# One conditioning slab in four of the lead summed by TensorE instead of VectorE, and loaded first of its four

## The diff under test

Of each pair's four slabs the fourth (the second block of shift) is no longer summed by VectorE. It is stored turned, so that TensorE can sum it with 16 matmuls of 128x128 weights and one moving column into one column of the eighth PSUM bank. These 16 matmuls stand in TensorE's program behind the first tile of the pair ahead (for the first pair: behind the turning of `X`). VectorE adds the bias from PSUM. The fourth slab is loaded first of the four, and all four of a pair's loads wait for the whole pair two before.

```diff
+LEAD_ORDER = (3, 0, 1, 2)
...
             def load_lead(a):
                 buf = a % LEAD_BUFS
                 if a >= LEAD_BUFS:
-                    sp.wait_ge(mod_done, a - LEAD_BUFS + 1)
+                    sp.wait_ge(mod_done, LEAD_MODS * (a // LEAD_MODS - 1))
...
             for pr in range(PAIRS):
-                for i in range(LEAD_MODS):
+                for i in LEAD_ORDER:
                     load_lead(LEAD_MODS * pr + i)
-                    if pr == 0 and i == 0:
+                    if pr == 0 and i == LEAD_ORDER[0]:
                         sp.dma_start(X[:], x_rows).then_inc(x_loaded, 16)
                         sp.dma_start(gl_w, w_gl).then_inc(gl_loaded, 16)
                 for i in range(LEAD_TILES):
...
             for pr in range(PAIRS + 1):
-                for i in range(LEAD_MODS):
+                for i in range(LEAD_MODS - 1):
                     if pr < PAIRS:
                         lead_mod(LEAD_MODS * pr + i)
                     if pr and i == 0:
                         lead_h(pr - 1)
-                    if pr and i < LEAD_TILES:
+                    if pr:
                         lead_tile(LEAD_TILES * (pr - 1) + i)
                 if pr < PAIRS:
-                    a, kts = LEAD_MODS * pr, slice(2 * pr, 2 * pr + 2)
-                    dve.wait_ge(mod_done, LEAD_MODS * (pr + 1))
-                    nc.vector.scalar_tensor_tensor(coef[:, 0, kts], mod_t[:, a:a + 2], 1.0, mod_bt[:, a:a + 2], ALU.add, ALU.add)
-                    nc.vector.tensor_tensor(coef[:, 1, kts], mod_t[:, a + 2:a + 4], mod_bt[:, a + 2:a + 4], ALU.add).then_inc(lead_coef, 1)
+                    a, kt = LEAD_MODS * pr, 2 * pr
+                    dve.wait_ge(mod_done, LEAD_MODS * pr + LEAD_MODS - 1)
+                    dve.wait_ge(lead_shift, pr + 1)
+                    nc.vector.scalar_tensor_tensor(coef[:, 0, kt:kt + 2], mod_t[:, a:a + 2], 1.0, mod_bt[:, a:a + 2], ALU.add, ALU.add)
+                    nc.vector.tensor_tensor(coef[:, 1, kt:kt + 1], mod_t[:, a + 2:a + 3], mod_bt[:, a + 2:a + 3], ALU.add).then_inc(mod_done, 1)
+                    nc.vector.tensor_tensor(coef[:, 1, kt + 1:kt + 2], ps[:, 7, pr:pr + 1], mod_bt[:, a + 3:a + 4], ALU.add).then_inc(lead_coef, 1)
...
+            def second_shift(pr):
+                a = LEAD_MODS * pr + LEAD_ORDER[0]
+                slab = lead_bufs[a % LEAD_BUFS]
+                pe.wait_ge(lead_loaded[a % LEAD_BUFS], 16 * (a // LEAD_BUFS + 1))
+                for kt in range(KT):
+                    last = mm(ps[:, 7, pr:pr + 1], slab[:, kt * P:(kt + 1) * P], c_col[:, 0, kt:kt + 1], start=kt == 0, stop=kt == KT - 1)
+                last.then_inc(lead_shift, 1)
+
             pe.wait_ge(xt_copied, PAIRS)
+            second_shift(0)
             pe.wait_ge(gl_loaded, 16)
             for pr in range(PAIRS):
...
                     stripe_tile(t, pr, None, slot=t % RING, bank=bank)
+                    if i == 0 and pr + 1 < PAIRS:
+                        second_shift(pr + 1)
```

More of the change, by code:

```diff
@@ L191, in build_kernel @@
         xt_copied, lead_coef, gl_done = sem("xt_copied"), sem("lead_coef"), sem("gl_done")
+        lead_shift = sem("lead_shift")
         hi_ready, lo_ready, tile_used, mod_done = sem("hi_ready"), sem("lo_ready"), sem("tile_used"), sem("mod_done")
@@ L1570, in _layout @@
     wa, ba = ada_w[0][:, :2 * D].T.reshape(2, PAIRS, 2, P, D)[::-1], ada_b[0][:2 * D].reshape(2, PAIRS, 2, P)[::-1]
-    mods, mod_b = [wa.transpose(1, 0, 2, 3, 4).reshape(LEAD, P, D)], [_cols(ba.transpose(1, 0, 2, 3).reshape(-1))]
+    lead_mods = wa.transpose(1, 0, 2, 3, 4).reshape(LEAD, P, D)
+    second = lead_mods[LEAD_ORDER[0]::LEAD_MODS]
+    lead_mods[LEAD_ORDER[0]::LEAD_MODS] = second.reshape(PAIRS, P, KT, P).transpose(0, 3, 2, 1).reshape(PAIRS, P, D).copy()
+    mods, mod_b = [lead_mods], [_cols(ba.transpose(1, 0, 2, 3).reshape(-1))]
     for name in MODS[2:]:
```

## What the kernel has to compute

```python
cs = jax.nn.silu(c)
mod = (cs @ ada_w[l] + ada_b[l])[:, None, :]
sh_a, sc_a, g_a, sh_m, sc_m, g_m = jnp.split(mod, N_MOD, axis=-1)
h = x * (1.0 + sc_a) + sh_a
y = gla_mixer(h, gla_w_in[l], ...)          # begins with  proj = h @ w_in
```

## Baseline

| what | value |
|---|---|
| time, median of 3 executions | 2312.42 us (2311.45 to 2313.75) |
| the profiled execution's own time, and its span | 2312.92 us, 2311.2 us |
| busy share of the span: TensorE, VectorE, ScalarE | 97%, 76%, 49% |
| share of the 16 DMA engines and GB/s, 20 to 30 us | 1.01, 415 |
| the same, 70 to 80 us | 1.00, 411 |
| the same, 90 to 100 us | 0.93, 374 |
| the same, 100 to 110 us | 0.96, 383 |
| the same, 120 to 130 us | 0.81, 320 |
| TensorE busy in 50 to 60 us, 80 to 90 us and 130 to 140 us | 6.49, 4.12 and 10.00 of 10 us |

### Profiler output for the unedited kernel

How to read it: one execution, slowest core, us unless ns; L and a number is a source line. 1 busy time by engine, 2 the same in 40 slices (tenths; PEclk the granted TensorE clock), 3 DMA queues, 4 the chain that set the end, 5 groups by cost and what they waited for, 6 DMA issues and landing times.

```text
span 2311.2 us, 30460 instructions
## 1 busy us (share of the span) xinstructions
PE 2245.3 (97%) x10180; PEld 1843.0 (80%) x10180; DVE 1755.2 (76%) x1709; ACT 1139.2 (49%) x1413; POOL 18.7 (1%) x42
## 2 busy tenths in 40 slices
PE   5799999999999999999999999999999999999997
PEld 3578878788888888888888878888888888888886
DVE  6989778888888888898877876787766445556656
ACT  3354455364444454444565555545444445444442
POOL 1000000000000000000000000000000000000000
PEclk8899999999999999999999999999999999999999
DMA  9979988859999999979759766783887555666563
GB/s 386 397 301 356 374 329 336 311 201 364 364 374 368 366 372 359 333 251 361 293 194 339 286 213 228 305 328 130 296 293 263 182 187 179 235 195 194 192 228 127
DMA packets 146393, 658.13 MB, mean 285 GB/s; under 512 B 16528, under 2 KB 16848, under 8 KB 115712
## 3 DMA queue, kind: packets, MB, share of 16 engines
q1 hardware_dynamic: 144000, 642.05, 75.8%
q0 software_dynamic: 2304, 14.92, 1.6%
HBM read 654.77 MB, written 2.13 MB: 284 GB/s over the span
## 4 chain that ended last, share of the span: by engine, by line
PE 89%; DVE 5%; DMA 3%; issue 2%; ACT 1%; SPq 0%; DVEq 0%; ACTq 0%
PE ps L1178 28%; PE ps L1179 28%; PE ps L1182 28%; DMA R<-in_mods 2%; PE ps L1271 2%; DVE w_lo L770 1%; DVE mod_w L775 1%; DMA raw<-in_tiles 1%; DMA mod_w<-in_mods 1%; PE ps L1284 1%; PE ps L1368 0%; PE ps L1383 0%; DVE R L775 0%; PE ps L1225 0%; ACT h_hi L473 0%
## 5 line engine op out<-in xcount | busy, mean ns | idle before, releaser
L770 DVE TENSOR_TENSOR w_lo<-raw,w_hi 128x1024 fp32r<-128x1024 f32 x756 | 919.3, 1223 | 481.7 <-ACT w_hi L383 431.8
L1178 PE MATMUL ps<-w_hi,h_hi 128*128 128x512 f32 x3024 | 1192.6, 394 | 0.0
L383 ACT ACTIVATE w_hi<-raw 128x1024 fp32r<-128x1024 f32 x756 | 798.0, 1060 | 790.7 <-PE ps L1182 607.9
L1179 PE MATMUL ps<-w_hi,h_lo 128*128 128x512 f32 x3024 | 1181.4, 391 | 0.0
L1182 PE MATMUL ps<-w_lo,h_hi 128*128 128x512 f32 x3024 | 816.6, 390 | 2.8 <-DVE w_lo L770 2.8
L1178 PEld LDWEIGHTS ps<-w_hi,h_hi 128*128 128x128 f32 x3024 | 570.8, 189 | 125.2 <-issue 6.1
L1182 PEld LDWEIGHTS ps<-w_lo,h_hi 128*128 128x128 f32 x3024 | 568.0, 188 | 123.8 <-DVE w_lo L770 4.8
L1179 PEld LDWEIGHTS ps<-w_hi,h_lo 128*128 128x128 f32 x3024 | 570.8, 189 | 116.8 <-issue 1.0
L775 DVE SCALAR_TENSOR_TENSOR mod_w<-mod_w,cs 128x2048 f32<-128x2048 f32 x200 | 457.2, 2286 | 24.3 <-DMA mod_w<-in_mods 16.4
L1078 DVE TENSOR_TENSOR h_lo<-R,h_hi 128x512 fp32r<-128x512 f32 x128 | 87.8, 686 | 7.0 <-ACT h_hi L672 7.0
L429 ACT ACTIVATE S<-ps,b1t 128x256 f32<-128x256 f32 x128 | 50.3, 476 | 66.3 <-PE ps L1271 66.3
(11 more groups left out here) (162 smaller groups left out, 731.7 us busy)
## 6 DMA issues: line engine op xcount, KB each, us to landing
raw<-in_tiles SPq DMA_DIRECT2D x756, 512.0 KB, 4.5
mod_w<-in_mods SPq DMA_DIRECT2D x200, 1024.0 KB, 7.3
R<-in_mods SPq DMA_DIRECT2D x16, 1024.0 KB, 10.6
R<-in_ln_rows POOLq DMA_DIRECT2D x8, 1024.0 KB, 8.5
R<-in_tiles SPq DMA_DIRECT2D x12, 512.0 KB, 6.7
G<-in_mods SPq DMA_DIRECT2D x4, 1024.0 KB, 11.1
S<-in_mods SPq DMA_DIRECT2D x4, 1024.0 KB, 13.0
G<-g_rows POOLq DMA_DIRECT2D x4, 1024.0 KB, 7.4
```

Of the source, the lines that this page charges most:

```text
L383: nc.scalar.activation(w_hi[:, slot, :], raw[:, slot, :], ACT.Copy).then_inc(hi_ready, 1)
L770: nc.vector.tensor_tensor(w_lo[:, slot, :], raw[:, slot, :], w_hi[:, slot, :].bitcast(F32), ALU.subtract)\
L1178: mm(dst, h_hi[:, kt, toks], w_hi[:, slot, c], start=start, stop=False, skip_group_check=more)
L1179: return mm(dst, h_lo[:, kt, toks], w_hi[:, slot, c], start=False, stop=False, skip_group_check=more)
```

## Forecast, written ahead of the run

The prediction took the lead to be bound by a loop of VectorE and slab loads: six longer loops, 11 us, plus 2.6 for the first pairs, about 14 us in all, giving 2326 us, 2309 to 2337 in 8 of 10 cases.

## Measured

Change in run time: +0.69%.

The changed kernel takes 2329.09 us (2326.32 to 2331.58) beside 2313.09 us for the kernel before in the same runs: ratio 1.0069, 95% interval 1.0057 to 1.0081, so 16.0 us slower. The profiled span grew from 2311.2 to 2327.3 us.

A forecast was written before the change was run, and what follows sets the result against it.

The forecast's parts named there:

- the loop of the loads: In the lead, the slab VectorE wants first becomes second in the queue: a loop grows from 14.5 to 16.4 us.
- The forecast's sum, 14 us: Over the lead, six loops give 11 us and the first pairs 2.6; saved VectorE time and TensorE's weight loads about cancel.
- Backlog of 0.7 us that vanishes, and 2.6 us for 1 MB: In each loop's landing, 0.7 us of queued loads comes off and 2.6 us for 1 MB at 400 GB/s is added.
- VectorE's relief is not in the loop: In the lead, the removed 2.28 us sum stood behind the low part releasing the loads; VectorE's 7.4 us in-loop stays.
- its opposite: In the lead, loads stay queued deep enough, DMA stays full, VectorE finishes some 4 us earlier: 2308 us; no separate chance.
- The end of the lead: At the last pair, the shorter sum gives back 2.3 us; TensorE's 16 weight loads, 4.6 us, delay it about as much.
- TensorE waits in the lead, so its work is free but for the end: In the lead TensorE waits, so VectorE, the loads and their order set its length; TensorE's matmuls count only at the end.

## Looking back

### Why the prediction was right, and where it was not

The change made the kernel 16.0 us slower (2329.09 beside 2313.09 us) because it lengthened two things that each set the pace of the lead, the first 140 us, in which eight pairs of blocks are worked off one after the other. One is the loop of the loads: a pair's first slab lands, VectorE sums it and works on to the low part that frees a buffer, the loads of the next pair are issued, and the next first slab lands. It went from 14.5 to 16.6 us a pair; with the load order alone changed it took 15.85 us and the kernel was 11.9 us slower. The other is TensorE's own work, 15.6 us a pair; with the 16 matmuls alone added the kernel was 9.0 us slower. The forecast was 2326 us and named the first as the whole cause; it holds, but the second was missed.

That the number came within 3 us is partly luck. The forecast's sum, 14 us, is all load order, since it sets TensorE's matmuls off against VectorE's saved time; but the order alone costs 11.9 us. With one of the 16 matmuls left the change costs 10.1 us, so 5.9 of the 16.0 us come with the matmuls, and they filled the gap.

| kernel | slab for TensorE loaded | matmuls a pair | against before |
|---|---|---|---|
| the change | first | 16 | +16.0 us |
| the change, slabs issued ahead of the last tile of the pair before | first | 16 | +13.0 us |
| the change with one matmul | first | 1 | +10.1 us |
| the kernel before with the load order alone | first | none | +11.9 us |
| the change with the load order put back | last | 16 | +10.0 us |
| the kernel before with the matmuls alone | last | 16, nothing waits for them | +9.0 us |
| the change with the load order put back and one matmul | last | 1 | -3.9 us |

- *The loop of the loads.* Forecast: the slab that VectorE wants first stands second in the queue, so a loop grows from 14.5 to 16.4 us. Measured: 16.6 us in the changed kernel, 15.85 us with the order alone, 16.05 us with the order and one matmul. This step was right, and the order alone, with no matmul added, makes the kernel 11.9 us slower.
- *Backlog of 0.7 us that vanishes, and 2.6 us for 1 MB.* Their sum, 1.9 us a loop, lies between the 1.4 us of the order alone and the 2.1 us of the changed kernel. With the order alone, 0.5 us of the 1.4 is the issue of one more slab in front, which the forecast didn't name, and 0.9 a longer landing (7.6 us on average, 6.7 before). The landings before reached 7.5 us, not 6.9, and the fourth slab landed about 2.4 us after the third, not 1.9, since each median counts from its own issue. What adds the last 0.7 us when the matmuls are there too is open: in every other pair the landing took 9.0 us instead of 7.7.
- *VectorE's relief is not in the loop.* Right: VectorE waited 4.9 us for the last pair's first slab in the changed kernel and 0.5 us before. With the order put back and one matmul, both costs gone, the change is 3.9 us faster than before, 2.4 us of it already at the start of the last pair. That time, 2309.39 us, is nearly the 2308 us that the forecast gave to its opposite, in which the loads stay queued deep enough. The opposite needed more than that: with the order put back and all 16 matmuls, the kernel was still 10.0 us slower.
- *The end of the lead.* Forecast: VectorE's saved 2.3 us and the 4.6 us of 16 weight loads at 0.29 us cancel. This is the step that failed. The matmuls took 4.27 us in the last stretch, near the estimate (3.6 us in five of the eight pairs), but TensorE's granted clock was at half behind them (0.50 of full speed from 140 to 144 us): the pair ahead of the last held TensorE for 16.1 us, and the end of the lead came 3.3 us later instead of at par.
- *TensorE waits in the lead, so its work is free but for the end.* This was taken for granted, and it was wrong. In one traced pair of the kernel before with the matmuls alone, 9.2 us of matmuls at the full clock (1.0 for four narrow ones, three tiles of 12 at 0.23 us), 4.6 us added and 2.4 us lost to the lower clock come to 16.2 us; the mean of five pairs there is 15.6, with one wait of 1.8 us in the five, above the old loop of 14.5. No one waits there for the added matmuls' result, and it still ran 9.0 us slower. In the changed kernel with the order put back a pair takes 15.6 us too, with TensorE busy for 60.00 of 60 us.
- *Why both together cost 16.0 us and not 20 or more.* They are mostly limits side by side, not costs in a row. VectorE takes up the last pair's first slab 15.5 us late; 11.7 us of that are there with the order alone, and the rest is the open part of the loop above. TensorE's length adds 3.3 us at the end, where nothing covers it. Of the 18.9 us at the start of the last pair 16 are left at the end of the kernel.

Curing one limit alone therefore gained little. With the slabs issued ahead of the last tile of the pair before, and still in the same order, VectorE's waits for a first slab were gone from the fifth pair on, and the kernel still took 2325.02 us, since TensorE then had no gap; about 3 us of that arose behind the lead, where the granted clock fell to 0.50.

### What to carry to other kernels

A load put first for an engine with slack goes to the cost of the engine that waits: find the loop that releases the next load, and count what stands in front inside it (one slab of 1 MB cost 1.4 us a loop here). Before moving work to an engine that waits, add up its time per period with the clock that it will have, and compare with the period, not with its idle share over the stage. Two changes that each cost 10 us may cost 16 together, and undoing one then shows 6, not 10: judge them by taking both away as well.

### What the runs showed of the hardware

The clock of TensorE fell with no idle time in the records. In the kernel before with the 16 matmuls alone, TensorE was busy with weight loads for 2.00 of 2.00 us from 114 to 116 and from 116 to 118 us, with one moving column for each, and the granted clock went from 1.00 (2.4 GHz) to 0.50 (1.2 GHz); it was back at the full pace at 122.97 us, 5 us after the last of these matmuls. The Trainium skill, "TensorE: Matmul & The Clock Gate", section "HAM oscillation — how this bites in real kernels", tells of the clock falling across waits between bursts of matmuls. Here it fell without a wait, behind matmuls of one moving column. The same work didn't always bring it down: 16 matmuls of 16 rows and 256 columns that follow the lead in both kernels were followed by 1.00 in the changed kernel with the load order put back, and by 0.50 in the one with the slabs issued earlier (windows from 156 to 160 us).

From the second pair on, a slab of 1 MB took TensorE 3.6 to 4.7 us as 16 float32 matmuls of one column, in 32 records, 1.6 to 2.1 times the 2.29 us of VectorE for a slab of that size; the first slab took it 5.0 to 6.0 us.
